# Key/value statistics two quarters later, query groups over three bank pairs

**Profiler page.** How to read it: one execution, slowest core, us unless ns; L and a number is a source line. 1 busy time by engine, 2 the same in 40 slices (tenths; PEclk the granted TensorE clock), 3 DMA queues, 4 the chain that set the end, 5 groups by cost and what they waited for, 6 DMA issues and landing times.

```text
span 2733.2 us, 34083 instructions; the slowest of 8 cores (2723.9 to 2733.2 us)
## 1 busy us (share of the span) xinstructions
PE 2505.5 (92%) x11852; PEld 1070.3 (39%) x11852; DVE 1220.4 (45%) x1820; ACT 964.3 (35%) x1275; POOL 51.0 (2%) x100
## 2 busy tenths in 40 slices
PE   5888886799999999667999999999999999999998
PEld 2333333233333333223444444444444444444443
DVE  2555565798998887574222222143221222221221
ACT  3544433788888896434111111121101100100100
POOL 1000000000000000000000000000000000000000
PEclk9988898899999999888999999999999999999999
DMA  9777512200000004131434343743343434343442
GB/s 178 141 154 156 109 25 38 50 24 24 24 18 23 1 1 93 31 62 31 89 66 85 70 80 75 185 93 62 62 93 62 93 62 93 62 89 66 82 104 93
DMA packets 27432, 201.41 MB, mean 74 GB/s; under 512 B 2944, under 2 KB 3200, under 8 KB 15104
## 3 DMA queue, kind: packets, MB, share of 16 engines
q0 software_dynamic: 13824, 153.26, 30.4%
q1 hardware_dynamic: 13440, 45.97, 5.4%
HBM read 344.09 MB, written 8.39 MB: 129 GB/s over the span
## 4 chain that ended last, share of the span: by engine, by line
PE 76%; DVE 9%; ACT 6%; issue 4%; DMA 3%; DVEq 0%; ACTq 0%; POOL 0%; SPq 0%; POOLq 0%
PE psum L288 74%; DVE arena L305 6%; ACT arena L302 5%; DMA arena<-xT_all 2%; DVE arena L329 1%; DVE arena L326 1%; DMA arena<-xT_own 1%; PE psum L732 1%; ACT L302 1%; PE psum L440 1%; DVE arena L322 0%; DVEq L156 0%; PE psum L292 0%; DVE arena L335 0%; ACTq L156 0%
## 5 line engine op out<-in xcount | busy, mean ns | idle before, releaser
L288 PE MATMUL psum<-arena 128*128 128x512 bf16 (+2 forms) x10724 | 2446.2, 386 | 133.0 <-DVE arena L305 45.7
L288 PEld LDWEIGHTS psum<-arena 128*128 128x128 bf16 (+1 forms) x10724 | 1037.8, 101 | 1491.9 <-issue 402.5
L302 ACT ACTIVATE arena<-psum 128x1024 bf16<-128x1024 f32 (+2 forms) x814 | 674.5, 862 | 1206.9 <-PE psum L288 1182.7
L305 DVE TENSOR_TENSOR arena<-arena 128x1024 f32<-128x1024 f32 (+5 forms) x1006 | 730.0, 726 | 503.1 <-ACT arena L302 393.1
L305 DVE TENSOR_TENSOR arena<-arena,psum 128x512 f32<-128x512 f32 x304 | 208.8, 687 | 791.0 <-PE psum L288 742.1
L302 ACT ACTIVATE arena<-arena 128x4 f32<-128x4 f32 (+6 forms) x210 | 168.2, 816 | 210.8 <-DVE arena L329 79.2
L302 ACT ACTIVATE arena<-psum,arena 128x256 f32<-128x256 f32 (+4 forms) x213 | 83.4, 430 | 151.8 <-DVE arena L326 78.1
L326 DVE RECIPROCAL arena<-psum 128x128 f32<-128x128 f32 x96 | 87.6, 936 | 6.5 <-PE psum L288 5.4
L302 ACT ACT_TABLE_LOAD x38 | 48.8, 1283 | 81.6 <-DVE arena L305 28.2
L440 PE MATMUL psum<-arena 128*32 128x256 bf16 x512 | 27.0, 293 | 50.0 <-ACT arena L302 49.9
L329 DVE TENSOR_REDUCE arena<-arena 128x4 f32<-128x512 f32 (+1 forms) x66 | 45.1, 683 | 32.4 <-ACT arena L302 29.6
(11 more groups left out here) (23 smaller groups left out, 52.0 us busy)
## 6 DMA issues: line engine op xcount, KB each, us to landing
arena<-wp POOLq DMA_DIRECT2D x16, 2048.0 KB, 14.8
arena<-wup POOLq DMA_DIRECT2D x16, 2048.0 KB, 13.2
arena<-wdn POOLq DMA_DIRECT2D x16, 2048.0 KB, 13.2
arena<-xT_all POOLq DMA_DIRECT2D x30, 1024.0 KB, 10.0
arena<-wq SPq DMA_DIRECT2D x16, 512.0 KB, 6.1
arena<-xT_own SPq DMA_DIRECT2D x16, 512.0 KB, 3.6
arena<-wout POOLq DMA_DIRECT2D x4, 2048.0 KB, 18.1
arena<-xT_own SPq DMA_DIRECT2D x8, 1024.0 KB, 32.0
```

What stands on the lines that cost most here:

```text
L288: P.add("pe", lambda e: e.matmul(out.ap, lhsT=lhsT.ap, rhs=rhs.ap, start=start, stop=stop), reads=[lhsT, rhs], writes=[out])
L302: P.add("act", lambda e: e.activation(out=out.ap, in_=in_.ap, func=func, **kw), reads=rds, writes=[out])
L305: P.add(eng, lambda e: e.tensor_tensor(out=out.ap, in0=in0.ap, in1=in1.ap, op=op), reads=[in0, in1], writes=[out])
```

**Timings so far.**

- time, median of 3 (lowest to highest): 2741.56 us (2740.68 to 2742.23)
- the profiled execution: own time, span: 2734.7 us, 2733.2 us
- TensorE, VectorE, ScalarE busy: 2505.5 us (92%), 1220.4 us (45%), 964.3 us (35%)
- mean granted TensorE clock, slowest core: 0.961
- TensorE waits for ScalarE at statistics bursts / at other matmuls: 49.9 us in 19 waits / 39.6 us in 16
- TensorE waits for VectorE at transposes: 36.6 us in 9
- a half tile of x (1,024 KB), 66 to 297 us: from issue to landing, median: 10.1 us

**Task.**

```python
def rms_norm(x, g):
    xf = x.astype(jnp.float32)
    y = xf * lax.rsqrt(jnp.mean(xf * xf, axis=-1, keepdims=True) + EPS)
    return (y * g.astype(jnp.float32)).astype(x.dtype)

h = rms_norm(x, norm_mix[l])                         # x: (1, 8192, 2048)
proj = h @ w_in[l]
q, k, v, zg, qm, gate_logits = jnp.split(proj, SPLIT_IDX, axis=-1)
q = apply_axial_rope(rms_norm(q.reshape(B, S, 8, 128), q_norm[l]), cos, sin)
k = apply_axial_rope(rms_norm(k.reshape(B, S, 2, 128), k_norm[l]), cos, sin)
v = v.reshape(B, S, 2, 128)
y_attn = self_attention(q, k, v) @ w_attn_o[l]       # softmax over all 8192 keys
y_gmlp = chunked_gmlp(jax.nn.gelu(zg), sgu_norm[l], w_spatial[l], b_spatial[l]) @ w_gmlp_o[l]
y_mem = memory_attention(qm, mem_n, w_mem_kv[l], mq_norm[l], mk_norm[l]) @ w_mem_o[l]
g_a, g_g, g_m = jnp.split(jax.nn.sigmoid(gate_logits), 3, axis=-1)
merged = g_a * y_attn + g_g * y_gmlp + g_m * y_mem
x = x + merged @ w_out[l]
h2 = rms_norm(x, norm_ffn[l])
x = x + jnp.square(jax.nn.relu(h2 @ w_ffn_up[l])) @ w_ffn_down[l]
```

**Modification.** The key/value tile is listed in a new order: bursts 2 and 3 of a tile's own statistics stand in its first half, bursts 0 and 1 of the next tile's in its second half; squares 2 instead of 3 run on VectorE; the key norm is cut in pieces, and the squares of x are listed between them. The query weights load over tiles 2 to 13 instead of 2 to 9. The query groups use three bank pairs, with sums, scaling, rotation and transposes of different groups interleaved; the operations of 512 elements become operations of 1,024. The last transposes and the two reciprocals of `r_bc` are listed inside the attention sweep.

```diff
@@ -427,7 +426,7 @@
     def squares(T, j):
         src = xs[(2 * T + j // 2) % 4][8 * (j % 2):8 * (j % 2) + 8]
         dst = sqs[j % 2].all()
-        if j < 3:
+        if j != 2:
             ACT(dst, src, AF.Square)
         else:
             TT(dst, src, src, ALU.mult)
...
@@ -459,7 +458,6 @@
             ACT(epsq[o].all(), t4, AF.Copy, scale=EPS / D, bias=EPS * EPS)
             MM(PS(1), w32m.all(), sd_bc.all(), True, True)
             ACT(r_bc[o].all(), PS(1), AF.Sqrt, scale=1.0 / D, bias=eps_col)
-            RECIP(r_bc[o].all(), r_bc[o].all())
...
@@ -473,42 +471,45 @@
         ACT(kvK[T % 2][sub], pb.v(lambda ap: ap[:, 0:256]), AF.Copy, scale=r)
         ACT(V[T * 4 + sub], pb.v(lambda ap: ap[:, 256:512]), AF.Copy, scale=r)
 
-    def k_pipe(T):
+    def k_sq_half(T, i):
+        hs = slice(2 * i, 2 * i + 2)
+        ACT(k_sq[hs], kvK[T % 2][hs], AF.Square)
+        RSUM(k_ss[4 * i:4 * i + 4], k_sq[hs].v(lambda ap: ap.rearrange("p g (h d) -> p (g h) d", d=128)))
+
+    def k_sqrt(T):
+        ACT(k_sd.all(), k_ss.all(), AF.Sqrt, scale=1.0 / 128.0, bias=eps_col)
+        RECIP(k_rs.all(), k_sd.all())
+
+    def k_rope(T):
         b = T % 2
         R2 = range(2)
         src = kvK[b].all()
-        sq, qn, b_ = k_sq.all(), k_qn.all(), k_b.all()
+        qn, b_ = k_qn.all(), k_b.all()
         out = krope[b].all()
         gh = lambda ap: ap.rearrange("p g (h d) -> p (g h) d", d=128)
         half = lambda ref, i: ref.v(lambda ap: ap[:, 2 * i:2 * i + 2])
         sm = lambda ref, i: ref.v(lambda ap: ap[:, 4 * i:4 * i + 4])
-        for i in R2:
-            ACT(half(sq, i), half(src, i), AF.Square)
-        for i in R2:
-            RSUM(sm(k_ss.all(), i), half(sq, i).v(gh))
-        for i in R2:
-            ACT(sm(k_sd.all(), i), sm(k_ss.all(), i), AF.Sqrt, scale=1.0 / 128.0, bias=eps_col)
-        for i in R2:
-            RECIP(sm(k_rs.all(), i), sm(k_sd.all(), i))
...
         for i in R2:
             TT(half(qn, i).v(gh), half(src, i).v(gh), sm(k_rs.all(), i).v(lambda ap: bc(ap.unsqueeze(2), [128, 4, 128])), ALU.mult)
         for i in R2:
             TT(half(qn, i).v(gh), half(qn, i).v(gh), g_k.v(lambda ap: bc(ap.unsqueeze(1), [128, 4, 128])), ALU.mult)
...
         for r in range(2):
             for f in R2:
                 TT(fsl(b_, f, 32 * r, 32), fsl(qn, f, 32 * (1 - r), 32), tab(1, f, 32 * r, 32), ALU.mult)
+        yield
         for f in R2:
             TT(fsl(qn, f), fsl(qn, f), tab(0, f), ALU.mult)
         for i in R2:
             TT(half(out, i), half(qn, i), half(b_, i), ALU.add)
+        yield
...
@@ -535,111 +536,144 @@
                 stat_burst(0, j)
     stat_copy(0)
     stat_end(0)
+    wq_at = [2 + (12 * c) // 16 for c in range(16)]
+
+    def x_next(T, half):
+        H = 2 * T + half + 4
+        if H < 2 * NT:
+            x_load(H)
+
+    kr = None
     for T in range(NT):
-        if T >= 1:
-            k_pipe(T - 1)
-        if T + 1 < NT:
+        nxt = T + 1 < NT
+        cs = [c for c in range(16) if wq_at[c] == T]
+        for c in cs:
+            sp_dma(wq_f[c % 2].all(), wq_d[:, c:c + 1, :], f"wqf{c % 2}")
+        if T > 0:
+            kv_evac(T - 1, 3)
+            k_sq_half(T - 1, 1)
+            squares(T, 3)
+            kv_mm(T, 0)
+            stat_burst(T, 2)
+            k_sqrt(T - 1)
+            kr = k_rope(T - 1)
+            if nxt:
+                squares(T + 1, 0)
+            kv_mm(T, 1)
+            x_next(T, 0)
+            stat_burst(T, 3)
+            stat_copy(T)
+            next(kr)
+            if nxt:
+                squares(T + 1, 1)
+            kv_mm(T, 2)
+            stat_end(T)
+            next(kr)
+        else:
+            x_next(T, 0)
+            squares(1, 0)
+            squares(1, 1)
+        if nxt:
             t_load(T + 1)
-        if 2 <= T < 10:
-            for c in (2 * (T - 2), 2 * (T - 2) + 1):
-                sp_dma(wq_f[c % 2].all(), wq_d[:, c:c + 1, :], f"wqf{c % 2}")
-        nxt = T + 1 < NT
+            stat_burst(T + 1, 0)
+        kv_evac(T, 0)
+        kv_evac(T, 1)
+        k_sq_half(T, 0)
+        if T > 0:
+            kv_mm(T, 3)
+        x_next(T, 1)
         if nxt:
-            squares(T + 1, 0)
-        for sub in range(4):
-            if nxt and sub < 3:
-                squares(T + 1, sub + 1)
-            if T > 0:
-                kv_mm(T, sub)
-            if nxt:
-                stat_burst(T + 1, sub)
-            if T > 0 and sub == 0:
-                stat_end(T)
-            kv_evac(T, sub)
-            if sub % 2 == 1:
-                H = 2 * T + sub // 2 + 4
-                if H < 2 * NT:
-                    x_load(H)
-        if 2 <= T < 10:
-            for c in (2 * (T - 2), 2 * (T - 2) + 1):
-                TS(wq_g[c], wq_f[c % 2][0], g_mix(c), ALU.mult)
-        if T == 10:
+            stat_burst(T + 1, 1)
+        kv_evac(T, 2)
+        if nxt:
+            squares(T + 1, 2)
+        for c in cs:
+            TS(wq_g[c], wq_f[c % 2][0], g_mix(c), ALU.mult)
+        if T > 0:
+            k_tr(T - 1)
+        if T == 14:
             sp_dma(tq[0].all(), cos_q, "tqc")
             sp_dma(tq[1].all(), sin_q, "tqs")
             for blk, src_blk in ((0, 1), (1, 0), (2, 3), (3, 2)):
                 COPY(gsw[blk * 32:(blk + 1) * 32], g_q.v(lambda ap: ap[:, src_blk * 32:(src_blk + 1) * 32]), eng="act")
-        if T == 11:
+        if T == 15:
             TT(tq[0].all(), tq[0].all(), g_q.v(lambda ap: bc(ap.unsqueeze(1), [128, 8, 128])), ALU.mult)
             TT(tq[1].all(), tq[1].all(), gsw.all().v(lambda ap: bc(ap.unsqueeze(1), [128, 8, 128])), ALU.mult)
-        if T >= 1:
-            k_tr(T - 1)
-        if nxt:
-            stat_copy(T + 1)
+
+    QB = [0, 2, 6]
 
     def q_mm(tt):
         H = (2 * (NT - 2) + tt // 2) % 4
         o = (tt % 2) * 128
         for half in range(2):
-            pb = KVB[2 * (tt % 2) + half]
+            pb = QB[tt % 3] + half
             for c in range(16):
                 MM(PS(pb), xs[H][c, o:o + 128], wq_g[c, half * 512:(half + 1) * 512], c == 0, c == 15)
 
...
-
-    def q_pipe(tt):
+    q_ss, q_sd, q_rs = ([B(132 + 0.5 * k, [8], F32), B(132.25 + 0.5 * k, [8], F32)] for k in range(3))
+    fl = lambda ap: ap.rearrange("p a b -> p (a b)")
+
+    def q_sum(tt):
         b = tt % 2
-        fl = lambda ap: ap.rearrange("p a b -> p (a b)")
-        sq, qn, b_ = (x.all().v(fl) for x in qsc[b])
+        sq = qsc[b][0].all().v(fl)
+        ACT(sq, PSN(QB[tt % 3], 2), AF.Square)
+        RSUM(q_ss[b].all(), sq.v(lambda ap: ap.rearrange("p (h d) -> p h d", d=128)))
+        ACT(q_sd[b].all(), q_ss[b].all(), AF.Sqrt, scale=1.0 / 128.0, bias=epsq[tt // 4][tt % 4:tt % 4 + 1])
+        RECIP(q_rs[b].all(), q_sd[b].all())
+
+    def q_scale(tt):
+        b = tt % 2
+        qn = qsc[b][1].all().v(fl)
+        pq = PSN(QB[tt % 3], 2)
+        for h in range(8):
+            ACT(qn.v(lambda ap: ap[:, h * 128:(h + 1) * 128]), pq.v(lambda ap: ap[:, h * 128:(h + 1) * 128]), AF.Copy,
+                scale=q_rs[b][h:h + 1])
+
+    def q_rope(tt):
+        b = tt % 2
+        qn, b_ = qsc[b][1].all().v(fl), qsc[b][2].all().v(fl)
         out = krope[b].all().v(fl)
-        R2 = range(2)
-        hsl = lambda ref, i: ref.v(lambda ap: ap[:, i * 512:(i + 1) * 512])
-        h4 = lambda ap: ap.rearrange("p (h d) -> p h d", d=128)
+        h8 = lambda ap: ap.rearrange("p (h d) -> p h d", d=128)
         r5 = lambda ap: ap.rearrange("p (h f r i) -> p h f r i", f=2, r=2, i=32)
-        bias = epsq[tt // 4][tt % 4:tt % 4 + 1]
-        pq = [PS(KVB[2 * b + i]) for i in R2]
-        for i in R2:
-            ACT(hsl(sq, i), pq[i], AF.Square)
-        for i in R2:
-            RSUM(q_ss[4 * i:4 * i + 4], hsl(sq, i).v(h4))
-        for i in R2:
-            ACT(q_sd[4 * i:4 * i + 4], q_ss[4 * i:4 * i + 4], AF.Sqrt, scale=1.0 / 128.0, bias=bias)
-        for i in R2:
-            RECIP(q_rs[4 * i:4 * i + 4], q_sd[4 * i:4 * i + 4])
-        for h in range(4):
-            for i in R2:
-                j = 4 * i + h
-                ACT(qn.v(lambda ap: ap[:, j * 128:(j + 1) * 128]), pq[i].v(lambda ap: ap[:, h * 128:(h + 1) * 128]), AF.Copy,
-                    scale=q_rs[j:j + 1])
         for r in range(2):
-            for i in R2:
-                TT(hsl(b_, i).v(lambda ap: r5(ap)[:, :, :, r, :]), hsl(qn, i).v(lambda ap: r5(ap)[:, :, :, 1 - r, :]),
-                   tq[1][tt].v(lambda ap: bc(ap.rearrange("p (f r i) -> p f r i", f=2, r=2, i=32)[:, :, r, :].unsqueeze(1), [128, 4, 2, 32])),
-                   ALU.mult)
-        for i in R2:
-            TT(hsl(qn, i).v(h4), hsl(qn, i).v(h4), tq[0][tt].v(lambda ap: bc(ap.unsqueeze(1), [128, 4, 128])), ALU.mult)
-        for i in R2:
-            TT(hsl(out, i), hsl(qn, i), hsl(b_, i), ALU.add)
+            TT(b_.v(lambda ap: r5(ap)[:, :, :, r, :]), qn.v(lambda ap: r5(ap)[:, :, :, 1 - r, :]),
```

(64 more changed lines are left out.)

**Estimate beforehand.** TensorE, with most work but standing still and slower behind waits, was taken to bound the key/value tiles and query groups; 60 + 40 - 5 = 95 us saved gives 2646 us, range 2622 to 2680.

**Effect.** Change in run time: -4.1%.

The new kernel is faster: ratio 0.9593, 95% interval 0.9551 to 0.9636. Against the 2741.12 us of the kernel before that is 2629.6 us, 112 us less (100 to 123). The profiled execution took 2621.1 us; its longest span is 2619.5 us (core 4), while five cores span 2605.6 to 2608.9 us, where the eight cores of the kernel before spanned 2723.9 to 2733.2 us. The span of the fastest core repeats better than that of the slowest: 2605.1 to 2605.6 us in the kernel after, 119 us under the kernel before. Where the slowest core is too coarse for a question, the fastest is given beside it.

A forecast was written before the change was run, and what follows sets the result against it.

The forecast's parts named there:

- The bursts wait because the next tile's squares stand behind the key norm; with the squares ahead they hide.: Key/value tiles: statistics matmuls wait 3.1 us a tile for ScalarE; squares ahead and bursts moved two quarters hide each burst.
- TensorE's floor is 17.7 us a tile, with friction 18.2.: Key/value tiles: 14.1 us of matmuls plus small work; 18.2 against 22.8 us saves 4.6 us, over 13 tiles 60 us.
- The loads are next, at 16.5 us.: Key/value tiles: DMA takes 17.6 us a tile, 16.5 us with query weights spread thinner, next behind TensorE's floor.
- The third bank pair and the order save 40 us in the query groups.: Query groups: three bank pairs and earlier scaling make eight groups of about 8 us plus 8 us tail, 73 against 113 us.
- Attention's first unit takes 5 us back.: Start of attention: two 3.3 us reciprocals and the last transposes fall there, first tiles stay load-bound; 5 us given back.
- The strongest way to slower was that loads don't follow, and ScalarE waits for them, 2775 us.: Key/value tiles: ScalarE waits for loads, each tile grows 5 us, queries give 40 back: 2775 us; chance of slower 0.04.

**Why the forecast was right in size and incomplete in its reason.**

The forecast was 2646 us within 2622 to 2680; measured were 2629.6 us (ratio 0.9593). The cause of the gain is that TensorE no longer waits, and so keeps its clock, in two stages. In the key/value tiles it is busy 228.95 of 231 us at a granted clock of 1.00, against 199.02 us at 0.88, and a tile takes 16.8 us against 22.3; with these tiles alone the kernel took 64 to 69 us less than the kernel before (2677 us by the ratio, 2671.9 by the median). The query groups now come every 7.4 us against 12.3, which, net of what attention takes back, is the other 43 to 51 us.

- *The bursts wait because the next tile's squares stand behind the key norm; with the squares ahead they hide.* This step was incomplete. The wait of 3.1 us a tile was rightly read, and slower matmuls do follow it (24 take 7.61 us where they take 4.41 with no wait ahead), but with the squares moved ahead and nothing else the kernel was 1.44% slower, with 87.0 us of waits at bursts against 49.9. A second limit of almost the same length lay behind the first: the reciprocal that scales the keys and values stood on VectorE behind some 8 us of rotation, ScalarE stood 7.35 us for it, and the squares and the third burst came after. The trace before showed it (over its first 500 us ScalarE waited 78.1 us for reciprocals, in 23 waits of up to 6.7 us), and the forecast did not follow it. With the rotation moved behind this reciprocal and nothing else, the time did not change (ratio 1.0007); both moves together gave 1.23%; the whole new listing of the tiles gave 2.32% with the old query groups. The forecast came out since the change frees the other limits as well, of which it named only the loads: the rotation is cut around the token reciprocal, VectorE's quarter of squares has a matmul group between itself and its burst, and a half tile of x is asked for 16 us ahead of its squares, where the old order, with the rotation moved, asked 9 us ahead and left ScalarE waiting for it. To that extent the hit is luck.
- *TensorE's floor is 17.7 us a tile, with friction 18.2.* Mis-sized: 16.8 us was measured, and no friction. Column turns, bursts and transposes were taken from rows in which part of them ran at the lower clock (3.9 us a tile). With no wait ahead their busy time is 3.2 us a tile, and since it overlaps its neighbours they add 2.7 us to the 14.1 us of the matmuls. The tile before was mis-sized too, 22.8 us, where the loads of successive tiles are issued 22.3 to 22.6 us apart, by core. So a tile saves 5.5 us or more and not 4.6. With the new tiles alone the kernel took 64 to 69 us less, where the forecast had 60: 4 to 9 of the 16 us by which it was too high.
- *The loads are next, at 16.5 us.* That they are next is right, but they did not bind at 16.8 us a tile: DMA is busy 0.95 from 66 to 264 us, and TensorE waits for nothing there. With the query weights loaded as before it waited at most 3.6 us there on any core at full clock, and the fastest core took 1 to 2 us more. A DMA share near 0.95 did not mean that a tile was waiting for data.
- *The third bank pair and the order save 40 us in the query groups.* The stage went from 112.8 to 66.6 us, 46 us; with attention's part the groups gave 43 to 51 us where the forecast had 35 (40 less 5), which is the larger part of its error. (Its own terms, eight groups of 8 us and 8 of tail, make 72 us and not 73.) The third pair has a small part in it: with two pairs the ratio was 0.9583 and the fastest core 7 us slower, the one wait that the pair saves being 4.31 us at the third group. The new listing did the rest. By the trace it is the order, since on VectorE a group's sums stand ahead of the rotation of the group before, so that its scaling follows at once and its banks come free while TensorE works on the next; what the wider operations add was not tried by itself.
- *Attention's first unit takes 5 us back.* It took 7.7 us more on one core (83.5 against 75.8 us to the end of the second unit). With the two reciprocals and the last transposes put back ahead of attention these units were 6.7 us shorter again and the whole took the same (ratio 0.9596): the work was moved, not hidden.
- *The strongest way to slower was that loads don't follow, and ScalarE waits for them, 2775 us.* The change did not meet it. The mechanism exists, though: with the rotation moved alone ScalarE waited 26 to 40 us for x, with both moves 1 to 20 us and some bursts behind it. The first was 4 us slower than the kernel before by its fastest core, the second still 38 us faster.

What stays open: which of the remaining pieces, the shift by two quarters, the cut rotation or VectorE taking the third quarter of squares and not the fourth, gives the last 30 to 35 us of the tiles was not tried one by one. Nor was the new query listing put on the old tiles: its share is the difference of two kernels.

**What to carry to other kernels.**

When one wait is read as the limit of a repeated tile, follow the chains of the other in-order engines through the same tile and compare their lengths: where limits are of nearly equal length, TensorE shows only the wait of one. Here removing either of two alone brought nothing, and moving work ahead lengthened the hidden one. Then follow the loads through the shorter tile as well: how long before its first use each is asked for. List a short operation that other engines need (here a reciprocal of four columns, 0.17 us) ahead of long ones that nobody needs soon. Take the cost of small matmuls from rows at full clock if the change takes the waits away. Where the slowest core scatters by 20 us, compare the fastest core too.

**What the runs showed of the hardware.**

VectorE held to its program order at a price of 7 us: the root was ready at 238.6 us, and a reciprocal of 0.17 us ran at 245.70 us, behind rotation operations that have nothing to do with it. By the Trainium skill, "TensorE: Matmul & The Clock Gate", section "Architectural detail: the array is 16× 32×32, not 1× 128×128", ScalarE and VectorE are strict first-in first-out queues; the trace agrees.

With TensorE busy throughout, two neighbouring cores sometimes ran slower with no wait ahead. In the profiled execution with the query weights loaded as before, cores 4 and 5 had a granted clock of 0.86 from 66 to 264 us, cores 0 to 3, 6 and 7 one of 1.00. Windows of core 5, then of core 2, of that kernel:

```profile
66.00:264.00 198.00, 198.00 (x1155) 87.93 (x1154) 119.06 (x202) 112.06 (x167) 12.97 (x21) 0.86 0.83 165
```

```profile
66.00:264.00 198.00, 198.00 (x1320) 93.05 (x1319) 134.29 (x228) 127.05 (x186) 12.66 (x24) 1.00 0.93 183
```

Both are busy all the time, but core 5 gets 1155 matmuls done and core 2 gets 1320. Core 5's groups of 16 take 4.38 us, not 3.63 us:

```profile
134.09 4.38 PE L288 MATMUL psum<-arena 128*128 128x512 bf16 x16
```

Its span is 2637.7 us against 2609.6 us, and the slowest core is the metric; such pairs account for much of the spread of the kernel after (2621 to 2639 us: its slowest execution has cores 6 and 7 at a mean clock of 0.971 and 0.968, the others at 0.98). The executions of the kernel before that are compared here lie within 2736.7 to 2744.0 us, but for one of 2754.3 us, with cores 4 to 7 at 0.948 to 0.954 in place of 0.96. What sets it off no run here shows.

The Trainium skill, "TensorE: Matmul & The Clock Gate", section "Seeing it yourself", tells of a peak-current limit that takes a whole die to 13/16 of the clock once three of its cores run dense matmuls. The ratio 3.63 / 4.38 = 0.83 is near 13/16 = 0.81, but the rest does not agree in this execution: the other two cores of that die stayed at 1.00, and in the profiled execution of the kernel after all eight ran the tiles at 1.00.
